# FFN up projections: shift columns and VectorE evacuation kept for the first eight groups only; later groups read a normed, split input

**Trace summary.** How to read it: one execution, slowest core, us unless ns; L and a number is a source line. 1 busy time by engine, 2 the same in 40 slices (tenths; PEclk the granted TensorE clock), 3 DMA queues, 4 the chain that set the end, 5 groups by cost and what they waited for, 6 DMA issues and landing times.

```text
span 977.2 us, 19548 instructions
## 1 busy us (share of the span) xinstructions
PE 933.1 (95%) x6882; PEld 861.5 (88%) x6882; DVE 704.9 (72%) x1132; ACT 537.5 (55%) x921; POOL 308.9 (32%) x272
## 2 busy tenths in 40 slices
PE   5988989999999999999979999999999999999996
PEld 5877556799999999988969999999999879899996
DVE  3997678678889788897886698555555873575764
ACT  3565655565666444655634666655444771674644
POOL 1952022227898011120051288640110000330012
PEclk9898999999999999999979999999999998999999
DMA  9856175167877988788615676555565332255421
GB/s 348 291 190 225 41 232 178 43 237 262 321 278 266 309 287 293 246 321 285 231 66 174 235 257 217 185 182 192 187 199 174 122 108 87 87 173 185 160 88 43
DMA packets 57052, 195.60 MB, mean 200 GB/s; under 512 B 6303, under 2 KB 9791, under 8 KB 56736
## 3 DMA queue, kind: packets, MB, share of 16 engines
q1 hardware_dynamic: 55312, 192.36, 58.0%
q0 software_dynamic: 1680, 2.44, 1.1%
HBM read 192.65 MB, written 1.07 MB: 198 GB/s over the span
## 4 chain that ended last, share of the span: by engine, by line
PE 84%; DVE 9%; ACT 3%; issue 3%; DMA 1%; POOL 0%; SPq 0%; DVEq 0%; ACTq 0%
PE bank L527 24%; PE bank L529 23%; PE bank L528 23%; DVE w_lo L1577 2%; PE bank L792 1%; PE bank L926 1%; PE bank L952 1%; PE bank L625 1%; ACT w_hi L1147 1%; PE bank L783 1%; DMA x<-x_in 1%; PE bank L825 1%; PE bank L634 1%; DVE ada_raw L1679 1%; PE bank L880 1%
## 5 line engine op out<-in xcount | busy, mean ns | idle before, releaser
L1577 DVE TENSOR_TENSOR w_lo<-raw,w_hi 128x1024 fp32r<-128x1024 f32 (+1 forms) x261 | 338.7, 1300 | 101.9 <-ACT w_hi L1147 99.4
L1147 ACT ACTIVATE w_hi<-raw 128x1024 fp32r<-128x1024 f32 (+1 forms) x261 | 272.4, 1045 | 166.6 <-PE bank L529 156.0
L527 PE MATMUL bank<-act_hi,w_hi 128*128 128x258 f32 (+1 forms) x872 | 251.1, 288 | 0.0
L529 PE MATMUL bank<-act_hi,w_lo 128*128 128x258 f32 (+1 forms) x872 | 247.5, 284 | 0.0
L528 PE MATMUL bank<-act_lo,w_hi 128*128 128x258 f32 (+1 forms) x872 | 246.1, 282 | 0.0
L527 PEld LDWEIGHTS bank<-act_hi,w_hi 128*128 128x128 f32 x872 | 166.5, 191 | 3.3 <-issue 2.8
L528 PEld LDWEIGHTS bank<-act_lo,w_hi 128*128 128x128 f32 x872 | 166.7, 191 | 1.0 <-issue 1.0
L529 PEld LDWEIGHTS bank<-act_hi,w_lo 128*128 128x128 f32 x872 | 165.6, 190 | 0.0
L528 PE MATMUL bank<-hid_lo,w_hi 128*128 128x256 f32 x512 | 141.4, 276 | 0.0
L527 PE MATMUL bank<-hid_hi,w_hi 128*128 128x256 f32 x512 | 141.4, 276 | 0.0
L529 PE MATMUL bank<-hid_hi,w_lo 128*128 128x256 f32 x512 | 141.4, 276 | 0.0
(11 more groups left out here) (349 smaller groups left out, 1815.0 us busy)
## 6 DMA issues: line engine op xcount, KB each, us to landing
raw<-weights SPq DMA_DIRECT2D x247, 512.0 KB, 4.0
ada_raw<-ada SPq DMA_DIRECT2D x88, 512.0 KB, 4.9
raw<-weights SPq DMA_DIRECT2D x14, 384.0 KB, 4.6
ada_more<-ada SPq DMA_DIRECT2D x8, 512.0 KB, 6.6
bias<-bias_by_distance SPq DMA_DIRECT2D x1, 2048.0 KB, 9.3
x<-x_in SPq DMA_DIRECT2D x1, 1024.0 KB, 7.7
ctx<-ctx_in SPq DMA_DIRECT2D x1, 1024.0 KB, 9.7
out<-result SPq DMA_DIRECT2D x4, 256.0 KB, 2.7
```

The lines of the kernel that those rows point to most:

```text
L527: pe.matmul(dst, w[0], a[0], start=start, stop=False)
L529: return pe.matmul(dst, w[1], a[0], start=False, stop=stop)
L1147: act.activation(w_hi[:, slot, 0:width_of(c)], raw[:, slot, 0:width_of(c)], ACT.Copy).then_inc(weight_hi, 1)
L1577: dve.tensor_tensor(w_lo[:, slot, 0:w], raw[:, slot, 0:w], w_hi[:, slot, 0:w].bitcast(fp32), ALU.subtract).then_inc(weight_lo, 1)
```

**Old kernel.**

| what | value |
|---|---|
| time, median of 3 runs (lowest, highest) | 980.67 us (978.28, 981.75) |
| the profiled execution's own time | 979.0 us |
| its span | 977.2 us |
| mean granted TensorE clock | 0.977 of full speed |
| PE busy | 933.1 us (95%) |
| VectorE busy | 704.9 us (72%) |
| ScalarE busy | 537.5 us (55%) |
| GpSimd busy | 308.9 us (32%) |
| chain that ended last | PE 84%, DVE 9%, ACT 3%, issue 3%, DMA 1% |

**Task.**

```python
def modulate(x, g, shift, scale):
    return rmsnorm(x, g) * (1.0 + scale) + shift

def squared_relu_mlp(h, w1, w2):
    return jnp.square(jax.nn.relu(h @ w1)) @ w2

# in each of the two layers of first_block; x is 256 tokens x 1024, w1 1024 x 4096, w2 4096 x 1024
x = x + g_m * o_lat
x = x + g_f * squared_relu_mlp(modulate(x, norm_ffn_g[i], sh_f, sc_f), ffn_w1[i], ffn_w2[i])
```

**Change tried.** In both FFNs a second form of the input is made while the first eight groups of the up projection run as before: VectorE writes x times gain times `rstd` into `sq`, ScalarE adds the shift and rounds to the high part (`n0_hi`, `n1_hi`), and VectorE makes the low part (`normed_low`), one k tile per group. Groups 9 to 32 multiply by these tiles, 256 columns, and ScalarE's ReLU reads the PSUM bank itself, with no VectorE evacuation and no `scaled`. The sums of adaptive weights leave the first eight groups (in the first FFN one per group is taken in groups 17 to 24; in the second FFN groups 9 to 24 hold them), and the load of the attention bias goes behind the first FFN's up projection. The added arrays take room that `table`, `onehot` and `rel` and other arrays leave.

```diff
--- before.py
+++ after.py
@@ -185,12 +185,14 @@
         scaled = sb("scaled", [P, 2, S + 2])
         rstd_tok = sb("rstd_tok", [P, 4])
         tile_f32 = sb("tile_f32", [P, 4, S])
+        eps = sb("eps", [P, 1])
+        sinks_raw = sb("sinks_raw", [P, H])
+        with ExitStack() as in_ffn:
+            normed_low = sb("normed_low", [P, KT, S], fp32r, in_ffn)
         sq = sb("sq", [P, KT, S])
         std = sb("std", [P, SC])
         rstd = sb("rstd", [P, SC])
         square_sum = sb("square_sum", [P, S])
-        eps = sb("eps", [P, 1])
-        sinks_raw = sb("sinks_raw", [P, H])
         ones = sb("ones", [P, P])
         mean = sb("mean", [P, P])
         small = sb("small", [P, 96])
@@ -225,6 +227,8 @@
             heads = sb("heads", [H, H], fp32r, mla)
             q_scale = sb("q_scale", [P, 2, 2, H], fp32, mla)
             gqk = sb("gqk", [P, 1], fp32, mla)
+        with ExitStack() as first_ffn:
+            n0_hi = sb("ffn0_normed", [P, KT, S], fp32r, first_ffn)
         late = hold.enter_context(ExitStack())
         bias = sb("bias", [P, 16, S], fp32, late)
         anti = sb("anti", [P, P], fp32, late)
@@ -232,9 +236,11 @@
             hid_hi = sb("hid_hi", [P, FFN // P, S], fp32r, ffn)
             hid_lo = sb("hid_lo", [P, FFN // P, S], fp32r, ffn)
             relu = sb("relu", [P, 2, S], fp32, ffn)
-            table = sb("table", [H, 2, MASKW], fp32, ffn)
-            onehot = sb("onehot", [33, 2, MASKW], fp32, ffn)
-            rel = sb("rel", [33, H], fp32, ffn)
+            with ExitStack() as first_ffn:
+                table = sb("table", [H, 2, MASKW], fp32, first_ffn)
+                onehot = sb("onehot", [33, 2, MASKW], fp32, first_ffn)
+                rel = sb("rel", [33, H], fp32, first_ffn)
+            n1_hi = sb("ffn1_normed", [P, KT, S], fp32r, ffn)
         with ExitStack() as gm:
             v_gm = sb("v_gm", [P, 2, GM], fp32, gm)
             u_gm = sb("u_gm", [P, GM // P, S], fp32, gm)
@@ -306,6 +312,10 @@
         cq_hi, cq_lo = om_hi[:, 0:3, :], om_lo[:, 0:3, :]
         ckv_hi, ckv_lo = (t[:, 3:7, :].rearrange("p (k c) s -> p k (c s)", c=2) for t in (om_hi, om_lo))
 
+        normed_hi = {"ffn0": n0_hi, "ffn1": n1_hi}
+        RELUS = {"ffn0": 0, "ffn1": KT}
+        IN_TILES = {"ffn0": KT, "ffn1": 2 * KT}
+
         def squares_before(norm):
             return 8 * norm
 
@@ -483,28 +493,40 @@
             for c in range(26, 30):
                 load_weights(c)
             for j in range(8):
-                if j % 2 == 0:
-                    load_ada(ADA_EARLY + j // 2)
                 load_weights(30 + j)
             sp.wait_ge(table_out, 1)
             sp.dma_start(scratch.rearrange("(t h) d -> h t d", t=2), table[:]).then_inc(table_stored, 16)
+            def load_both(first, last):
+                with sp.Fori(first, last) as it:
+                    for j in range(8):
+                        if j % 2 == 0:
+                            load_ada(ADA_EARLY + j // 2, it)
+                        load_weights(30 + j, it)
+
+            for j in range(8):
+                if j % 2 == 0:
+                    load_ada(ADA_EARLY + j // 2)
+                load_weights(38 + j)
+            for j in range(8):
+                load_ada(ADA_EARLY + 4 + j)
+                load_weights(46 + j)
+            load_both(3, 5)
             sp.wait_ge(table_stored, 16)
+            sp.wait_ge(matmul_steps, after_chunk[chunk0["ffn0_up"] + 31])
             skewed = bass.AP(scratch.tensor, 0, [[1, P], [MASKW, 16], [1, S]])
             sp.dma_start(bias[:], skewed).then_inc(table_skewed, 16)
-            with sp.Fori(1, 12) as it:
-                for j in range(8):
-                    if j % 2 == 0:
-                        load_ada(ADA_EARLY + j // 2, it)
-                    load_weights(30 + j, it)
+            load_both(5, 12)
             with sp.Fori(0, 2) as it:
                 for j in range(8):
                     load_weights(126 + j, it)
+            for j in range(8):
+                load_weights(142 + j)
             with sp.Fori(0, 2) as it:
                 for j in range(8):
                     if j % 2 == 0:
                         load_ada(72 + j // 2, it)
-                    load_weights(142 + j, it)
-            c = 158
+                    load_weights(150 + j, it)
+            c = 166
             with sp.Fori(0, (count.chunks - c) // 8) as it:
                 for j in range(8):
                     load_weights(c + j, it)
@@ -832,8 +854,10 @@
                 sum_squares(norm)
                 then_turn()
                 run(stage)
+                n_hi = normed_hi[split]
                 with pe.Fori(1, 4) as it:
-                    run(project(up, 8, act_and_shift, width=S + 2, locals_=range(8), it=it, per=8, banks=4))
+                    run(project(up, 8, lambda k: (n_hi[:, k, :], normed_low[:, k, :]), locals_=range(8), it=it, per=8,
+                                a_wait=lambda k: IN_TILES[split] + k + 1, a_sem=in_lo_done, banks=4))
                 with pe.Fori(0, 4) as it:
                     for i in range(8):
                         pe.wait_ge(weight_lo, at(chunk0[down_] + i + 1, it, 8))
@@ -1369,17 +1393,29 @@
                 up, down_ = stage + "_up", stage + "_down"
                 norm(norm_number)
                 after_norm()
-                with act.Fori(0, 4) as it:
+                n_hi, m = normed_hi[stage], SHIFT1 if stage == "ffn0" else SHIFT3
+                for g in range(8):
+                    i = split0[stage + "_hid"] + g
+                    convert(chunk0[up] + g + 4)
+                    act.wait_ge(split_lo, i - 1)
+                    act.wait_ge(evacuated, group0[up] + g + 1)
+                    act.activation(relu[:, g % 2, :], scaled[:, g % 2, 0:S], ACT.Relu,
+                                   bias=scaled[:, g % 2, S:S + 1]).then_inc(relu_ready, 1)
+                    act.wait_ge(relu_ready, RELUS[stage] + g + 3)
+                    act.activation(hid_hi[:, g, :], relu[:, g % 2, :], ACT.Square).then_inc(split_hi, 1)
+                    for k in ((0, 1) if g == 0 else (g + 1,) if g + 1 < KT else ()):
+                        act.wait_ge(in_src, IN_TILES[stage] + k + 1)
+                        act.activation(n_hi[:, k, :], sq[:, k, :], ACT.Identity,
+                                       bias=mods[:, m, k:k + 1]).then_inc(in_hi_done, 1)
+                with act.Fori(1, 4) as it:
                     for g in range(8):
                         n = group0[up] + g
                         i = split0[stage + "_hid"] + g
-                        r = 32 * (stage == "ffn1") + g
                         convert(chunk0[up] + g + 4, it, 8)
                         act.wait_ge(split_lo, at(i - 1, it, 8))
+                        act.wait_ge(matmul_steps, at(after_group[n], it, 8))
+                        act.activation(relu[:, g % 2, :], bank[(g + 2) % 4][:, 0:S], ACT.Relu).then_inc(evacuated, 1)
                         act.wait_ge(evacuated, at(n + 1, it, 8))
-                        act.activation(relu[:, g % 2, :], scaled[:, g % 2, 0:S], ACT.Relu,
-                                       bias=scaled[:, g % 2, S:S + 1]).then_inc(relu_ready, 1)
-                        act.wait_ge(relu_ready, at(r + 3, it, 8))
                         act.activation(hid_hi[:, ds(it * 8 + g, 1), :], relu[:, g % 2, :],
                                        ACT.Square).then_inc(split_hi, 1)
                 def down(first, last):
@@ -1855,14 +1891,43 @@
                 up, down_ = stage + "_up", stage + "_down"
                 norm(number)
 
+                n_hi, m = normed_hi[stage], SHIFT1 if early else SHIFT3
+
+                def normed_source(k):
+                    dve.scalar_tensor_tensor(sq[:, k, :], x[:, k, :], gain[:, 2 if early else 4, k:k + 1], rstd[:, 0:S],
+                                             ALU.mult, ALU.mult).then_inc(in_src, 1)
+
+                def normed_rest(k):
+                    dve.wait_ge(in_hi_done, IN_TILES[stage] + k + 1)
+                    dve.scalar_tensor_tensor(normed_low[:, k, :], sq[:, k, :], mods[:, m, k:k + 1],
+                                             n_hi[:, k, :].bitcast(fp32), ALU.add, ALU.subtract).then_inc(in_lo_done, 1)
+
+                def first_part():
+                    for g in range(8):
+                        if g == 0:
+                            normed_source(0)
+                        else:
+                            normed_rest(g - 1)
+                        if g + 1 < KT:
+                            normed_source(g + 1)
+                        else:
+                            normed_rest(g)
+                        dve.wait_ge(relu_ready, RELUS[stage] + g + 1)
+                        evacuate(up, g, scaled[:, g % 2, :], width=S + 2)
+                        convert(chunk0[up] + g + 4)
+
                 def up_part(first, last, mods_from=None):
                     with dve.Fori(first, last) as it:
```

(44 more changed lines are left out.)

**Outcome.** Change in run time: +0.84%.

The changed kernel takes 990.19 us, the median of 11 runs (983.53 to 995.61), against 981.09 us before (11 runs, 978.28 to 984.92). The ratio is 1.0084, with a 95% interval of 1.0061 to 1.0107: the change costs about 8 us. The execution that was profiled is the shortest of the eleven, 983.5 us, so that its trace shows only a part of the loss.

A forecast was written before the change was run, and what follows sets the result against it. TensorE was taken to bound both up projections, so time follows matmul spacing: 980.7 us before, minus 7.6 for narrower matmuls, plus 1 for GpSimd's lag and the moved bias load, gives 974.0 us, range 970.5 to 981.5.

The forecast's parts named there:

- charged 1 us: Both FFNs: GpSimd lags more where groups carry a sum but recovers in down; with the moved bias load, 1 us.
- gain per matmul: Up projections, groups 9 to 32: 258 to 256 columns takes 118.3 ns to 111.7, 6.6 ns on 1,152 matmuls, 7.6 us.
- the quick kind: New up stage: 256-column products assumed at the quicker of two speeds; in the slow kind the gain is 1.5 us in all.
- GpSimd's lag: Up groups: GpSimd needs 3.1 us per group against TensorE's 2.68, four banks hold several groups, and it recovers in down.
- The 985 us: First FFN: GpSimd paces 24 groups at 3.1 us, not 2.84, costing 6 us against 2 won; slower overall given 0.10.
- The first eight groups: Up projections: two VectorE tile operations of about 0.4 us each make about 2.8 us by a group of 2.84; this fits.
- The moved bias load: Load moved behind the first FFN's up projection: shares the 1 us charge with GpSimd's lag.

**Why the prediction was wrong.**

The prediction took 6.6 ns off each of 1,152 matmuls in the up projections, charged 1 us for a slower GpSimd and the moved load, and said 974.0 us, with 970.5 to 981.5 as the range. The kernel became slower, by 8 to 9 us (990.2 against 981.1).

**The main cause of the measured outcome** is three losses on TensorE, together far larger than the 2.2 us that the narrower operand wins. One is a stall at the change from up to down in the first FFN: 2.7 us of waiting and 1.7 us lost to the lower clock behind it. The second is the spacing of matmuls in code that the change doesn't touch: the 768 matmuls of a down projection start 117.8 ns apart in place of 113.3, which is 3.4 us for each down projection that it hits (90.3 us in place of 86.9). The third is low tiles that come late behind the first eight groups, 2.5 us in the two FFNs.

**The gain per matmul was mis-sized.** The prediction compared up products (258 columns) with down products (256 columns) and put the whole difference on the two columns. It divided 20 us by the 169 and 179 matmuls that lay wholly or in part in them, 118.3 and 111.7 ns; by their starts they were 119.7 and 113.3 ns apart, and a group of 24 took 2.87 us and not 2.84. The difference, 6.4 ns, hardly changes by that. In the kernel before with only the width changed, the spacing went from 119.7 to 118.3 ns, 1.4 ns; in the changed kernel it went to 117.8, a group to 2.83 us in place of the 2.68 assumed, which makes 1.9 ns x 1,152 = 2.2 us and not 7.6. The rest of the difference was no matter of width: 256-column products have two spacings. The prediction had seen this, as the mean of one matmul was 276 ns in one stage and 281 in another on the same tiles, and it chose the quick kind for the new stage. The spacing was the slow one in all twelve up stages that were profiled with the new tiles.

**The spacing of the down projections was not in the sum at all.** In the kernel before, a stream over the old input tiles came ahead of them, and all four down stages that were profiled behind it (with its 258 columns, or narrowed to 256) ran at 113.3 ns. Behind the stream over the new tiles at 117.8 ns, of eight down stages that began without a stall six were slow throughout, one began quick and turned slow after 10 us, and one stayed quick. In a kernel without the stall, twelve matmuls of 258 columns of the old tiles, put between the stages, made both down projections quick (985.3 us), and twelve of 256 columns of the new tiles left both slow (990.2 us): 5.0 us between the medians of two kernels with the same number of matmuls, of the 6.8 us that two stages at 3.4 make. The two profiled executions lie only 1.8 us apart, as the stretch between the FFNs was 3.7 us longer in the first. The gMLP output product there ran at 117.8 ns in it and at 113.3 in the second; over the eight profiles it was slow in four and quick in four, in the kernel before too. So a stage's spacing can change without an edit near it. That the new stream makes a slow down projection likelier is shown better than by how much.

**GpSimd's lag was seen, and its effect misplaced.** The prediction feared that GpSimd would pace the up groups through the banks. It did not: four banks took up the lag, and groups 9 to 32 show no wait but those for the late low tiles. The 985 us that it gave for that case is nearer to the measured time, but by a path that wasn't taken. It charged 1 us because "it recovers in down". But the first down groups rotate over two banks, and wait for the ReLU of the last up groups, which wait for GpSimd. A lag of 10.3 us there was enough for the 2.7 us of waiting. In the kernel before the lag at that place was 8.8 us, and it cost nothing: VectorE emptied a bank into one of the two `scaled` buffers once the ReLU of two groups before was done, and so the bank that the first down group wants was free at 306.0 us, 0.9 us before that group began. With ScalarE's ReLU reading the bank itself, those two groups of slack are gone. With the down products in banks of their own the stall and the fall of the clock were gone at the same lag; with eight sums cut to 8 columns the lag was 4.2 us and they were gone too. So the eight sums, one per group in groups 17 to 24, make 6.1 us of the lag: GpSimd then takes 3.3 us a group and TensorE 2.83.

**The first eight groups were under-costed.** The two tile operations were put at 0.4 us each, and the group at about 2.8 us, which would fit. They take 0.96 and 0.83 us. The size that was assumed is near what they take alone: while GpSimd stood idle, the first of the two took 0.48 to 0.49 us, and beside a GpSimd operation 0.96. VectorE then needs 3.1 us per group, the last low tiles come late, and TensorE's starts show gaps worth 1.2 us in the first FFN and 1.3 in the second.

**The sum after the fact**, for an execution with one slow down projection: 2.7 + 1.7 (stall and clock) + 2.5 (late tiles) + 3.4 (second down projection) - 2.2 (up) = 8.1 us, against 8 to 9 measured between the medians. For the profiled execution of 983.5 us, whose second down projection was quick, the same sum is 4.7 us; its span is 4.4 us above that of the profile before. The rest isn't assigned: over the eight profiles the stretch between the FFNs took 156.8 to 160.5 us, and what follows the second FFN 242.0 to 245.2. Nor is it known in how many executions a down projection is slow; only the profiled ones show it. The moved bias load cost nothing that the trace shows: TensorE waits for no load in either down projection, and the first took 86.9 us apart from the 1.7 us of the lower clock behind the stall.

**Cutting the stall wins less than its length in the trace.** With the down products in banks of their own the kernel took 987.0 us, and with the short sums 985.9, in place of 989.4; these medians don't lie clear of the spread. In both profiles that have the stall, the first down projection behind it ran at 113.4 ns. In the two without it, it ran at 117.8 from its start or after 10 us, so that 3.1 to 3.4 of the 4.4 us of stall and lower clock were given back. That the stall ended the slow stream is the reading that fits; it wasn't tested by itself.

What sets which of the two spacings a stream falls into isn't settled. A down projection mostly kept the 117.8 ns of the up projection ahead of it, but not always, and twelve matmuls of 258 columns of the old tiles ended it in both FFNs of one profile, where twelve of 256 columns of the new tiles did not. Whether the width or the tiles did this is open: 256 columns of the old tiles, in the kernel before, were followed by quick down projections too. The mechanism inside TensorE isn't shown.

**What to carry to other kernels.**

Before the rate of one stage is promised to another, look for a stage of the same shape that has another rate: if there is one, the shape doesn't set the rate, and the difference is no gain to count on. Follow a helper engine's lag to the next change of stage and count the banks there: slack of four banks in a loop is worth little if the next loop rotates over two. And measure untouched stages too, since a change can move them: here up to 3.4 us per FFN were lost in the down projections, whose code was the same. Where such a stage varies by itself, a difference of one profile is no proof; a control that differs in one thing is.

**What the runs showed of the hardware that was not expected.**

- Back-to-back matmuls of 256 float32r columns at the full clock, each with its own weight load, start 113.3 or 117.8 ns apart, evenly for tens of us, on the same instructions, tiles and data. In one profile a stream went from 113.3 to 117.8 at one start 219 ns after the last, for the remaining 79 us of its stage; in another, two starts 235 and 195 ns after the ones before them left it at 113.3.
- The Trainium skill, TensorE: Matmul & The Clock Gate, section Step-by-step: what each phase is for, gives the distance of back-to-back matmuls as the columns at 2.4 GHz plus about 2.5 ns. By that it would be an estimated 109.2 ns for 256 columns. These streams, float32r with a weight load for every matmul, show 113.3 at best, and for them the measurement decides.
- Two columns more (258) cost 1.4 ns on the same tiles, 119.7 against 118.3 ns. A stream over these tiles doesn't run evenly with either width: starts lie 114 to 125 and 113 to 124 ns apart. Over the new tiles, at 117.8 ns in the mean, they lie 113 to 123 ns apart.
- The same VectorE operation on 128x256 float32 tiles (`sq`) took 0.48 to 0.49 us while GpSimd stood idle and 0.96 to 0.97 us beside a GpSimd operation, in both FFNs.
- A stall of 3 us in a stream that was otherwise dense was followed by 3.4 us at 1.2 GHz, which added 1.7 us to the 2.7 us of waiting.
